# Attention's mask, bias tables and biases move to the place of the spilled x

### What does this kernel compute?

```python
def second_block(x, c, ctx, ...):
    h = _rmsnorm(x, pre_g[i]) * (1.0 + sc[:, None, :]) + sh[:, None, :]
    hc = _rmsnorm(ctx, pre_g[i]) * (1.0 + sc_c) + sh_c
    parts = _split_in(h @ w_in[i])
    q = _apply_rope(_heads(parts[4]), cos, sin)
    k = _apply_rope(_heads(parts[5]), cos, sin)
    v = _heads(parts[6])
    kv_c = hc @ w_in[i][:, K_OFF:V_END]
    ...
    attn = _neighbourhood_attention(q, k, v, k_c, v_c, rpb[i])   # scores + bias(rpb), window mask, softmax
    y_a = (silu(z_a) * b_gate * _dwconv3(c_gate * x_in, conv_w, conv_b)) @ w_out_conv
    y_b = (silu(z_b) * attn_o) @ w_out_attn
    y = (sigmoid(g_a) * y_a + sigmoid(g_b) * y_b) @ w_o
    x = x + gt[:, None, :] * _rmsnorm(y, post_g[i])
```

### What was edited?

Tables, mask and biases change places with `sig_gb`, and the buffers that followed the old places (two of the probabilities, `sig_g`) move with them. SyncE fetches the mask and the table of head 0 ahead of v2's weights, once x is written out and h is made, and the table of head 1 between v2's two groups. GpSimd makes the first six biases between v2's two groups. The padding of `u_pad`, which now lies where `sig_gb` was, waits for `yb_ready` in place of `zo_ready`.

```diff
-        sgb = [at(f"sig_gb{i}", 24 + i, [P, T]) for i in range(DT)]
+        sgb = [at(f"sig_gb{i}", 51 + i, [P, T]) for i in range(DT)]
...
-        mask = at("mask", 51, [P, 3, NB])
-        bias = [at(f"bias{i}", 52, [P, 3, NB], part=256 + 768 * i) for i in range(2)]
-        toep = [at(f"toeplitz{i}", 55, [P, ROWS, TOEP], part=256 + ROWS * TOEP * i) for i in range(2)]
-        pr = [at(f"prob{i}", s, [P, T]) for i, s in enumerate((57, 58, 99, 32, 30, 31))]
+        mask = at("mask", 24, [P, 3, NB])
+        bias = [at(f"bias{i}", 25, [P, 3, NB], part=256 + 768 * i) for i in range(2)]
+        toep = [at(f"toeplitz{i}", 28, [P, ROWS, TOEP], part=256 + ROWS * TOEP * i) for i in range(2)]
+        pr = [at(f"prob{i}", s, [P, T]) for i, s in enumerate((30, 31, 99, 32, 57, 58))]
...
-        sg = [at(f"sig_g{i}", 51 + i, [P, T]) for i in range(4)]
+        sg = [at(f"sig_g{i}", 24 + i, [P, T]) for i in range(4)]
...
 # VectorE, behind w_out_attn
-                dve.wait_ge(*zo_ready.at(DT - 1))
+                dve.wait_ge(*yb_ready.at(DT - 1))
...
 # GpSimd
                 for key in ("q2", "k2"):
                     for g in range(2):
                         gemm(key, g, DT, rope_times(key))
-                for g in range(2):
-                    gemm("v2", g, DT)
...
-                filler = g_b()
+                gemm("v2", 0, DT)
                 for v in range(3):
                     make_bias(0, v)
+                gemm("v2", 1, DT)
+                filler = g_b()
                 for _ in range(24):
                     next(filler)
...
 # SyncE
-            for key in ("q2", "k2", "v2"):
+            for key in ("q2", "k2"):
                 for g in range(2):
                     gemm(key, g, DT)
-            sp.wait_ge(*full.at("vc_t", 3))
-            sp.wait_ge(*v_ready.at(DT - 1, 1))
-            sp.wait_ge(*vc_ready.at(3))
+            sp.wait_ge(*spilled.at("second"))
+            sp.wait_ge(*h_ready.at("second", DT - 1))
             sp.e.dma_start(mask[:, :, :], A["mask"].rearrange("v p k -> p v k")).then_inc(mask_landed.mark(), 16)
             load_toeplitz(0)
+            gemm("v2", 0, DT)
             load_toeplitz(1)
+            gemm("v2", 1, DT)
```

### Where does the old version spend its time?

How to read it: one execution, slowest core, us unless ns; L and a number is a source line. 1 busy time by engine, 2 the same in 40 slices (tenths; PEclk the granted TensorE clock), 3 DMA queues, 4 the chain that set the end, 5 groups by cost and what they waited for, 6 DMA issues and landing times.

```text
span 2670.1 us, 28692 instructions
## 1 busy us (share of the span) xinstructions
PE 2423.8 (91%) x11181; PEld 1855.1 (69%) x11181; DVE 1001.9 (38%) x1872; ACT 1008.6 (38%) x1651; POOL 1116.2 (42%) x616
## 2 busy tenths in 40 slices
PE   5999879899999989987989999987997888999997
PEld 2777647577777758764756777775786666888886
DVE  1678852131112169985213111215211582203322
ACT  2335564333223232556434331324222573322223
POOL 1347724433434534872443343452432322444443
PEclk7999989899999989998989999998998998999998
DMA  6544301244453333220123343332222111343331
GB/s 208 197 158 150 103 1 48 95 158 158 165 178 131 95 96 91 87 69 7 48 95 107 130 135 134 102 88 87 64 63 62 48 25 33 102 129 100 89 101 48
DMA packets 166678, 265.72 MB, mean 100 GB/s; under 512 B 28304, under 2 KB 52368, under 8 KB 166544
## 3 DMA queue, kind: packets, MB, share of 16 engines
q1 hardware_dynamic: 158192, 249.54, 29.5%
q10 hardware_dynamic: 8352, 14.35, 1.6%
HBM read 255.46 MB, written 8.39 MB: 99 GB/s over the span
## 4 chain that ended last, share of the span: by engine, by line
PE 77%; DVE 10%; ACT 6%; POOL 3%; issue 2%; DMA 1%; SPq 0%; DVEq 0%; ACTq 0%
PE bank L571 23%; PE bank L573 22%; PE bank L572 22%; DVE bank L1751 3%; DVE acc L1777 2%; PE bank L541 2%; DVE y L1656 1%; POOL w_lo L2122 1%; PE bank L860 1%; PE bank L699 1%; POOL conv_acc L2168 1%; PE bank L846 1%; DVE x_all L1650 1%; PE bank L553 1%; PE bank L836 1%
## 5 line engine op out<-in xcount | busy, mean ns | idle before, releaser
L2122 POOL TENSOR_TENSOR w_lo<-w_raw,w_hi 128x1024 fp32r<-128x1024 f32 x344 | 815.1, 2392 | 1057.5 <-ACT w_hi L1043 1057.0
L571 PE MATMUL bank<-h_hi,w_lo 128*128 128x512 f32 x1728 | 699.1, 405 | 67.0 <-POOL w_lo L2122 39.1
L572 PE MATMUL bank<-h_lo,w_hi 128*128 128x512 f32 x1728 | 681.1, 394 | 0.0
L573 PE MATMUL bank<-h_hi,w_hi 128*128 128x512 f32 x1728 | 681.0, 394 | 0.0
L1043 ACT ACTIVATE w_hi<-w_raw 128x1024 fp32r<-128x1024 f32 x344 | 341.6, 1040 | 840.0 <-PE bank L573 813.0
L571 PEld LDWEIGHTS bank<-h_hi,w_lo 128*128 128x128 f32 x1728 | 328.7, 190 | 191.4 <-issue 115.3
L573 PEld LDWEIGHTS bank<-h_hi,w_hi 128*128 128x128 f32 x1728 | 329.2, 191 | 71.4
L572 PEld LDWEIGHTS bank<-h_lo,w_hi 128*128 128x128 f32 x1728 | 329.9, 191 | 66.3 <-issue 3.1
L1751 DVE SCALAR_TENSOR_TENSOR bank<-a_pad,params,bank 128x512 f32<-128x512 f32 x406 | 275.8, 748 | 1.9
L571 PE MATMUL bank<-f_hi,w_lo 128*128 128x512 f32 x512 | 202.2, 395 | 7.7 <-DVE columns L1596 7.7
L573 PE MATMUL bank<-f_hi,w_hi 128*128 128x512 f32 x512 | 200.2, 391 | 0.0
(11 more groups left out here) (287 smaller groups left out, 3235.0 us busy)
## 6 DMA issues: line engine op xcount, KB each, us to landing
w_raw<-in_w_ff SPq DMA_DIRECT2D x128, 512.0 KB, 4.3
w_raw<-in_w_in SPq DMA_DIRECT2D x112, 512.0 KB, 3.7
w_raw<-in_w_ada SPq DMA_DIRECT2D x96, 512.0 KB, 4.7
w_raw<-in_w_in SPq DMA_DIRECT2D x64, 256.0 KB, 3.1
w_raw<-in_w_out SPq DMA_DIRECT2D x32, 512.0 KB, 3.8
w_raw<-in_w_mod SPq DMA_DIRECT2D x24, 512.0 KB, 5.6
x_spill<-x_all ACTq DMA_DIRECT2D x3, 2048.0 KB, 10.6
x_old<-x_spill ACTq DMA_DIRECT2D x2, 2048.0 KB, 9.2
```

The source lines that it names most:

```text
L571: pe.e.matmul(ps, w_lo[t][:, c0:c0 + P], hi, start=first, stop=False, skip_group_check=True)
L572: pe.e.matmul(ps, w_hi[t][:, c0:c0 + P], lo, start=False, stop=False, skip_group_check=True)
L573: return pe.e.matmul(ps, w_hi[t][:, c0:c0 + P], hi, start=False, stop=last, skip_group_check=True)
L2122: pool.e.tensor_tensor(w_lo[t][:, place], raw[s][:, 0:size], w_hi[t][:, place].bitcast(F32), ALU.subtract).then_inc(raw_free[s], 1)
```

### How fast was the old version?

| what | before |
|---|---|
| median of 3 runs | 2664.9 us |
| profiled execution, its own time | 2671.69 us |
| its span | 2670.1 us |
| TensorE busy | 2423.8 us (91%) |
| GpSimd busy | 1116.2 us (42%) |
| ScalarE, VectorE busy | 1008.6 us, 1001.9 us (38% each) |
| granted TensorE clock, mean | 0.943 |
| bias additions on GpSimd (L2278) | 34.9 us, 48 of 746 ns |

### Faster or slower?

The kernel now needs 0.52% less time.

The changed kernel takes 2649.36 us (median of 4 runs, 2647.85 to 2649.71) beside 2665.57 us for the kernel before (median of 4 runs). The ratio is 0.9948, with a 95% interval from 0.9934 to 0.9961: about 14 us faster by the ratio, 16.2 us by the medians.

A forecast was written before the change was run, and what follows sets the result against it. The prediction took TensorE as the limit where the change acts. From 2664.9 us it took 14.7 us for the hole and 0.6 us for the clock, giving about 2649.6 us, range 2645.5 to 2655.0.

The forecast's parts named there:

- The hole and its chain: Before g_b, TensorE idles 19.16 us behind mask, tables, six bias additions and the weight split; shortening it gives 14.7 us.
- The size of what is left: Ahead of g_b, ScalarE's high half (about 1.0 us), then GpSimd's 4.63 us low half remain: hole about 4.4 us.
- Room for the additions during v2: In v2, GpSimd's idle 15.44 us has room for one table's issue, landing and the additions, about 10 us.
- The clock: Around g_b's start, up to 1.9 us more comes back if the clock stays up; a third, 0.6 us, counted.
- Nothing given back: In attention, later loads follow GpSimd and TensorE as before and only move forward, so no time should be lost.

### Why was the prediction right, and where it missed?

The main cause is this. After v2, TensorE could go on with g_b only when GpSimd had made the low half of g_b's second weight block. In GpSimd's program this split stood behind six bias additions for attention, and those stood behind tables fetched only after v2 was drained. TensorE was idle for 19.16 us. In the changed kernel tables and additions are done during v2, and the idle time is 4.61 us; the kernel went from 2665.57 to 2649.36 us, a ratio of 0.9948 (0.9934 to 0.9961).

Point by point:

- **The hole and its chain (right).** The prediction read a chain of tables, additions and split off the timeline. Two kernels that break it in different places both have the gain: with the early fetch but the additions in their old place behind v2, 2648.22 us; with the old places and the late fetch but the split ahead of the additions, 2650.07 us; both beside 2663.27 us for the kernel before. With the new places alone, the fetch late and the additions ahead of the split, it took 2661.96 us, a ratio of 0.9997. It is thus the pair that costs, late tables and a split behind them.
- **The size of what is left (right).** It forecast 4.4 us, one high half of 1.0 us less what TensorE's last transposes cover, and a split of 4.63 us. It is 4.61 us in all three kernels without the long chain. The gain from the hole is 14.55 us where 14.7 was forecast. These 4.61 us are spent on g_b's second weight block, because g_b's program asks for both of a group's blocks (`feed.both`) before its first product; the first block's split had ended about 15 us before the second's began. No run here starts g_b with the first block alone.
- **Room for the additions during v2 (right).** About 10 us were forecast in an idle stretch of 15.44 us; wait and additions took 9.46 us, and 6.04 us stayed idle.
- **The clock (wrong).** The prediction said that up to 1.9 us more comes back if the clock stays up over the short hole, and counted 0.6 us as a gain. The clock did not stay up: its mean over the 4.61 us was 0.85, and g_b's first 5.60 us then ran at 0.51, the half level of 1.2 GHz, beside 3.88 us at 0.52 before. From g_b's start to attention's first score it took 19.07 us, and 18.25 us before: 0.8 us lost between these two profiles, none won. But the length of the slow stretch doesn't follow from the hole's. After equal holes of 4.61 us it was 5.60 us in two kernels and 3.55 us in the one with the split first; after the long hole it was 3.88 us in the kernel before and 5.10 us in the one with the new places alone. So the runs show neither a gain nor a cost of clock from the shorter hole.
- **Nothing given back (right for the waits).** TensorE's waits in attention are the same before and after (on GpSimd's splits 12.2 and 12.1 us). Attention itself was 2.3 us shorter in the profile (214.4 to 212.1 us), which nobody forecast. Over the five profiles its length goes with the granted clock in it: 210.7 us at 0.95 with the new places alone, 212.1 us at 0.94 in the changed kernel and in the one with the early fetch and the additions behind v2, 214.4 us at 0.93 before, 215.0 us at 0.92 with the split first. Why the clock differs is open. The three kernels with the new places are the three shorter ones, one profile each, so whether the places have a part in it is not shown; by total time the new places alone gave a ratio of 0.9997 (0.9988 to 1.0006), a gain of at most about 3 us.

From v2's end on, the two profiles differ by 16.0 us, and the parts sum to that: 14.55 us from the hole, less 0.8 us of clock, and 2.3 us in attention. Without attention's part it is 13.7 us, near the 14 us that the ratio of 0.9948 stands for. The total came out at 2649.36 us for a forecast of 2649.6, closer than its terms, and so close by luck: the 0.6 us of clock did not come, and attention's 2.3 us, which nobody forecast and which are not shown to belong to the change, covered it.

The Trainium skill, in "PSUM — Partial Sum Buffer", section "Engine vs sequencer instructions", says that the queues of ScalarE, VectorE and GpSimd are strictly first in, first out. The traces agree: before, ScalarE's high halves were done at 2045.76 us, and GpSimd still began the low half only at 2059.47 us, when the last addition ahead of it was done.

The Trainium skill's "TensorE: Matmul & The Clock Gate", in "What's actually happening", says that the number of slow matmuls at a start changes from run to run. The 3.55 to 5.60 us after equal holes fit that, but they are of three different kernels; no run here shows one kernel's start twice.

### What carries over to other kernels?

Where the limiting engine waits for a helper, look at what stands ahead of that instruction in the helper's own program, and ask for each whether its consumer needs it sooner; a helper that waits for a late transfer holds back everything behind it. Try the reorder first: here six additions moved behind one split give, with 2650.07 us, what the early fetch and an exchange of buffers give; the ratios to the kernel before are 0.9953 and 0.9948, and their intervals overlap. Count a shortened hole as its difference in length, and don't add the clock to it: here the clock stayed at half for 3.55 to 5.60 us after holes of 4.61 us, and for 3.88 and 5.10 us after holes of about 19 us.

### What did the runs show of the hardware that was not expected?

TensorE's clock was at half after every hole ahead of g_b, long or short. The slow stretch after a hole of 4.61 us lasted 5.60, 5.60 and 3.55 us, after one of 19.16 us 3.88 us, and after one of 18.95 us 5.10 us. The lines of its end, first the kernel with the early fetch and the additions behind v2:

```profile
2043.80:2049.40 5.60, 5.60 (x13) 4.45 (x14) 0.00 (x0) 0.00 (x0) 0.00 (x0) 0.51 0.58 163
2049.40:2060.00 10.60, 10.60 (x48) 8.77 (x47) 0.00 (x0) 1.20 (x2) 0.00 (x0) 1.00 0.12 24
```

and the one with only the split moved ahead:

```profile
2042.75:2046.30 3.55, 3.55 (x9) 2.83 (x10) 0.00 (x0) 0.00 (x0) 0.00 (x0) 0.55 0.26 51
2046.30:2060.00 13.70, 13.70 (x62) 11.31 (x61) 0.00 (x0) 1.20 (x2) 4.25 (x6) 1.00 0.41 111
```

and the one with the new places alone, after its hole of 18.95 us:

```profile
2058.15:2063.25 5.10, 5.10 (x12) 3.99 (x13) 0.00 (x0) 0.00 (x0) 0.00 (x0) 0.52 0.65 184
2063.25:2077.00 13.75, 13.75 (x62) 11.08 (x60) 0.00 (x0) 1.20 (x2) 0.00 (x0) 1.00 0.09 19
```

The clock of 0.51 to 0.55 in the first line of each is the half level, and that of 1.00 in the second the full one, 2.4 GHz.
